# Seven buffers for the modulation weights of a two-block model, and their products spread two to a slot

**Profiler page.** One profiled execution on the slowest core, in us unless ns is written; L12 is line 12 of the kernel. 1 busy time (PEld: TensorE's weight loads), 2 busy tenths in 40 slices (PEclk: granted clock), 3 DMA queues, 4 the chain that ended last, 5 costly groups with the idle time before them and its releaser, 6 DMA issues.

```text
span 1453.5 us, 25105 instructions; the slowest of 8 cores (1423.6 to 1453.5 us)
## 1 busy us (share of the span) xinstructions
PE 1306.5 (90%) x10491; PEld 924.2 (64%) x10491; DVE 908.9 (63%) x1792; ACT 543.3 (37%) x1161; POOL 201.8 (14%) x168
## 2 busy tenths in 40 slices
PE   8989999998989999699999999999998878688875
PEld 5986776677878869577775788887853223134221
DVE  3796654567786859976455687864226664326763
ACT  4434312055445464352122555553122444202442
POOL 0540210010000015404001000000001233101231
PEclk8776899999999999799999999999799999989998
DMA  7340211088879744310002999998813999996995
GB/s 242 130 145 30 60 32 31 17 257 294 294 268 303 262 138 147 133 37 32 32 17 91 323 313 319 321 312 266 289 51 117 333 337 330 336 335 225 327 335 209
DMA packets 43055, 293.07 MB, mean 202 GB/s; under 512 B 5376, under 2 KB 5760, under 8 KB 8640
## 3 DMA queue, kind: packets, MB, share of 16 engines
q1 hardware_dynamic: 29696, 203.59, 42.0%
q0 software_dynamic: 11520, 83.89, 17.2%
q10 hardware_dynamic: 1728, 4.00, 1.0%
HBM read 291.33 MB, written 0.13 MB: 201 GB/s over the span
## 4 chain that ended last, share of the span: by engine, by line
PE 51%; DMA 21%; DVE 19%; ACT 4%; issue 3%; POOL 1%; POOLq 0%; DVEq 0%; SPq 0%; ACTq 0%
DMA sb<-in_experts,sb 12%; DMA ring<-in_w 8%; PE banks L985 7%; PE banks L793 7%; PE banks L548 5%; PE banks L972 4%; DVE sb L1397 3%; PE banks L852 3%; DVE sb L1141 3%; PE banks L563 2%; PE banks L710 2%; PE banks L615 2%; DVE sb L1169 2%; PE banks L2342 2%; PE banks L698 2%
## 5 line engine op out<-in xcount | busy, mean ns | idle before, releaser
L985 PE MATMUL banks<-ff_high,ff_hidden 128*128 128x512 f32 x512 | 176.9, 407 | 22.8 <-DVE ff_hidden L1074 22.8
L548 PE MATMUL banks<-sb 128*128 128x512 bf16 x522 | 160.8, 400 | 2.3 <-DVE sb L3103 1.3
L2680 DVE SCALAR_TENSOR_TENSOR sb<-sb,banks 128x1024 f32<-128x1024 f32 x80 | 97.7, 1221 | 101.3 <-DMA sb<-in_experts,sb 95.5
L2342 PE MATMUL banks<-sb 128*64 128x512 f32 x320 | 90.1, 643 | 62.7 <-ACT sb L2837 62.5
L972 PE MATMUL banks<-ff_high 128*128 128x256 f32 x496 | 140.1, 283 | 3.6 <-DVE ring_r L1058 3.6
L972 PE MATMUL banks<-hT_r,ff_high 128*128 128x256 f32 x496 | 139.1, 280 | 0.0
L972 PE MATMUL banks<-ff_high,ring_r 128*128 128x256 f32 x496 | 138.8, 280 | 0.0
L1058 DVE TENSOR_TENSOR ring_r<-ring,ff_high 128x1024 fp32r<-128x1024 f32 x64 | 78.2, 1222 | 88.0 <-ACT ff_high L1629 87.9
L1397 DVE SCALAR_TENSOR_TENSOR sb<-sb 128x1024 f32<-128x1024 f32 x112 | 131.8, 1219 | 0.4 <-DMA sb<-in_w_mod 0.4
L563 PE MATMUL banks<-mix_h,mix_w 128*128 128x256 f32 x608 | 121.0, 302 | 11.3 <-POOL ring_r L589 10.6
L985 PEld LDWEIGHTS banks<-ff_high,ff_hidden 128*128 128x128 f32 x512 | 98.9, 193 | 47.5 <-DVE ring_r L1062 26.2
(11 more groups left out here) (377 smaller groups left out, 2285.8 us busy)
## 6 DMA issues: line engine op xcount, KB each, us to landing
ring<-in_w SPq DMA_DIRECT2D x116, 1024.0 KB, 7.2
sb<-in_w_mod SPq DMA_DIRECT2D x48, 1024.0 KB, 9.5
sb<-in_w SPq DMA_DIRECT2D x23, 1024.0 KB, 18.7
sb<-in_post ACTq DMA_DIRECT2D x4, 512.0 KB, 4.7
sb<-in_ctx SPq DMA_DIRECT2D x2, 1024.0 KB, 17.6
sb<-in_ln SPq DMA_DIRECT2D x16, 128.0 KB, 7.1
sb<-in_c_rows ACTq DMA_DIRECT2D x3, 512.0 KB, 5.8
sb<-in_const SPq DMA_DIRECT2D x1, 1448.0 KB, 22.2
```

The costliest lines, as they stand in the source:

```text
L548: pe.matmul(k.psum[bank][:, :], k.zero[:, :], k.zero_row[:, :], start=True, stop=True)
L985: m = pe.matmul(ps[4 + 2 * tb + half][:, :], g[:, t], w, start=False, stop=False, skip_group_check=True)
L2342: m = pe.matmul(ps[ACC[1]][side(d), :], k.wcol[g % 2], v[:, D + d * HD2:D + (d + 1) * HD2], start=g == 0, stop=g == n_gathers - 1)
L2680: v.scalar_tensor_tensor(u, u, 1.0, k.banks[:, at * BANK:(at + 2) * BANK], ALU.mult, ALU.mult, accum_out=k.raw_a[:, g:g + 1]).then_inc(k.d ...
```

**Old kernel.**

| | before |
|---|---|
| time, median of 3 | 1448.62 us (1444.59 to 1458.72) |
| profiled execution | 1455.85 us, slowest core's span 1453.5 us |
| spans of the eight cores | 1423.6 to 1453.5 us |
| TensorE busy | 1306.5 us (90%) |
| VectorE busy | 908.9 us (63%) |
| ScalarE busy | 543.3 us (37%) |
| read from HBM, one core | 291.33 MB, 201 GB/s over the span |
| loads into the ring | 116 of 1024 KB, median 7.2 us from issue to landing |
| loads of modulation chunks | 48 of 1024 KB, median 9.5 us |
| modulation products | 112 on VectorE, 131.8 us busy, mean 1219 ns |

**Computes.**

```python
for l in range(2):                       # first block, x is 256 x 1024
    h = rms_norm(x, pre_mix_w[l])
    ...                                  # convolution, attention, gated delta rule, w_out
    h = rms_norm(x, pre_mlp_w[l])
    y = jnp.square(jax.nn.relu(h @ w_ff1[l])) @ w_ff2[l]      # 1024 -> 4096 -> 1024
    x = x + rms_norm(y, post_mlp_w[l])

silu_c, silu_ctx = jax.nn.silu(c), jax.nn.silu(c_ctx)         # second block
for i in range(2):
    ml = (silu_c @ w_mod[i] + b_mod[i])[:, None, :]           # w_mod[i] is 1024 x 6144
    mc = silu_ctx @ w_mod[i] + b_mod[i]
    sh1, sc1, g1, sh2, sc2, g2 = jnp.split(ml, 6, axis=-1)
    csh1, csc1, ... = jnp.split(mc, 6, axis=-1)
    hx = x * (1.0 + sc1) + sh1
    hc = ctx * (1.0 + csc1) + csh1
    ...                                  # i = 0: latent attention, i = 1: pooling
    x = _post_norm(x, y, g1, ...)
    x = _post_norm(x, _peer(x * (1.0 + sc2) + sh2, ...), g2, ...)
```

**Modification.** There are seven buffers for modulation chunks. Three lie where the three lay, one in memory that the mixer has left, and three behind the two product rows. Chunk n of a layer goes into buffer n modulo 7. Chunks 1 and 2, and then 0, 3 and 4, are fetched in the mixer, ahead of the ring loads of the feed-forward network; chunks 5 and 6 follow the second and the fourth of those ring loads. Inside the loop a chunk is fetched when the one seven before it has been read. In layer 0 the products of chunk 0 with the second row move from slot 0 to slot 3 of the group, so each slot has two products. The context is loaded in layer 1 alone. Two semaphores are merged with others, an unused buffer name goes, and a small tile (`diag_r`) moves.

```diff
+MOD_ALL, MOD_BUFFERS = KT * MOD_CHUNKS, 7
+MOD_EARLY = (1, 2)
+MOD_AFTER = ((0, 3, 4), (), (5,), (), (6,))
+
+def mod_row(lay, u):
+    return (u, 0) if u < MOD_CHUNKS else (0, 1) if lay == 0 else None
+
+def mod_freed(lay, chunk):
+    last = MOD_CHUNKS if lay == 0 and chunk % MOD_CHUNKS == 0 else chunk % MOD_CHUNKS
+    return MOD_BASE[lay] + chunk // MOD_CHUNKS * MOD_OPS[lay] + MOD_PAIR * (last + 1)
...
-    k.diag_r = shaped(at(18432, TB * P), TB, P)
+    k.diag_r = shaped(at(17440, TB * P), TB, P)
...
-    k.mod_in = [k.sb[:, k.ff_hi + SPLIT + i * SLOT:k.ff_hi + SPLIT + (i + 1) * SLOT] for i in range(MOD_CHUNKS)]
+    low = [k.ff_hi + SPLIT + i * SLOT for i in range(MOD_CHUNKS)] + [k.free + 18432]
+    high = [k.mod_at + MOD_PAIR * D + i * SLOT for i in range(MOD_BUFFERS - len(low))]
+    k.mod_in = [k.sb[:, i:i + SLOT] for i in low + high]
...
     def modulation(i, u):
-        if u < MOD_CHUNKS:
-            v.wait_ge(k.mod_loaded[u], i * 16 + lay * (16 * KT) + 16)
-            rows = 2 if u == 0 and lay == 0 else 1
-            for ctx in range(rows):
-                for tt in range(MOD_PAIR):
-                    col = i * MOD_PAIR + ((MOD_TILES if ctx else u * 16) + tt)
-                    w = k.mod_in[u][:, tt * D:(tt + 1) * D]
-                    product = w if ctx == rows - 1 else k.mod_product[tt]
-                    v.scalar_tensor_tensor(product, w, 1.0, k.c_rows[ctx], ALU.mult, ALU.mult,
-                                           accum_out=k.mod_raw[:, lay, bass.ds(col, 1)]).then_inc(k.mod_added, 1)
+        row = mod_row(lay, u)
+        if row is not None:
+            part, ctx = row
+            chunk = i * MOD_CHUNKS + part
+            b = chunk % MOD_BUFFERS
+            v.wait_ge(k.mod_loaded[b], mod_arrived(lay, chunk))
+            for tt in range(MOD_PAIR):
+                col = i * MOD_PAIR + ((MOD_TILES if ctx else part * 16) + tt)
+                w = k.mod_in[b][:, tt * D:(tt + 1) * D]
+                product = k.mod_product[tt] if (lay, u) == (0, 0) else w
+                v.scalar_tensor_tensor(product, w, 1.0, k.c_rows[ctx], ALU.mult, ALU.mult,
+                                       accum_out=k.mod_raw[:, lay, bass.ds(col, 1)]).then_inc(k.mod_added, 1)
...
             used(pos - RING, lay)
             load(pos % RING, base + pos)
+        k.J1.evac(sp, ("tyt", len(LEVELS) - 1, GRP - 1), lay)
+        for chunk in MOD_EARLY:
+            mod_load(lay, chunk)
+        sp.wait_ge(k.o_ready.sem, k.o_ready.at(None, lay))
+        for chunk in MOD_AFTER[0]:
+            mod_load(lay, chunk)
         for j in range(RING):
             used(STREAM.prior[("ff", 0, j)], lay)
             load(STREAM.ring("ff", j), base + (MIX_SLOTS + j))
-
-        sp.wait_ge(k.h_rstd.sem, k.h_rstd.at(4, lay))
-        for c in range(MOD_CHUNKS):
-            mod_load(c, lay * (KT * MOD_CHUNKS) + c)
-        sp.dma_start(k.ctx[:, :, :], k.dram["ctx"].rearrange("(t p) d -> p t d", p=P)).then_inc(k.ctx_loaded, 16)
+            for chunk in MOD_AFTER[1 + j]:
+                mod_load(lay, chunk)
+
+        if lay == DEPTH - 1:
+            sp.wait_ge(k.h_rstd.sem, k.h_rstd.at(4, lay))
+            sp.dma_start(k.ctx[:, :, :], k.dram["ctx"].rearrange("(t p) d -> p t d", p=P)).then_inc(k.ctx_loaded, 16)
         for i in range(0, FF_SLOTS // 4 - 1):
             for u in range(4):
                 sp.wait_ge(k.weights_used, STREAM.used("ff", u, lay) + i * 4)
                 load(STREAM.ring("ff", u), base + i * 4 + (MIX_SLOTS + 4 + u))
-                if u < MOD_CHUNKS:
-                    sp.wait_ge(k.mod_added, i * MOD_OPS[lay] + (MOD_BASE[lay] + MOD_PAIR * (u + 1 + (lay == 0))))
-                    mod_load(u, lay * (KT * MOD_CHUNKS) + i * MOD_CHUNKS + (MOD_CHUNKS + u))
+                chunk = i * MOD_CHUNKS + (u if 0 < u < MOD_CHUNKS else 0)
+                if u > 0 and chunk + MOD_BUFFERS < MOD_ALL:
+                    sp.wait_ge(k.mod_added, mod_freed(lay, chunk))
+                    mod_load(lay, chunk + MOD_BUFFERS)
```

More of the change, by code:

```diff
@@ L91, with mod_arrived @@
 MOD_BASE = (0, KT * MOD_OPS[0])
+MOD_ALL, MOD_BUFFERS = KT * MOD_CHUNKS, 7
[6 more added lines that the diff above has]
+    return MOD_BASE[lay] + chunk // MOD_CHUNKS * MOD_OPS[lay] + MOD_PAIR * (last + 1)
+def mod_arrived(lay, chunk):
+    b = chunk % MOD_BUFFERS
+    return 16 * (lay * len(range(b, MOD_ALL, MOD_BUFFERS)) + chunk // MOD_BUFFERS + 1)
 class Stream:
@@ L1217, in head @@
     def head(h):
-        wait(k.sc_exp, 2 * h + 2)
+        wait(k.sc_exp, TB * (2 * h + 2))
         st.link(v.reciprocal(k.rsum[:, 2 * h:2 * h + 2, :], k.ssum[:, 2 * h:2 * h + 2, :]))
@@ L1532, in exponentials @@
                                  accum_out=k.ssum[:, m_, qb:qb + 1])
-                m.then_inc(k.sc_exp2.sem if qb == 0 else k.sc_exp.sem, 1)
+                m.then_inc(k.sc_exp.sem, 1)
     def out_head(h):
@@ L1725, in used, with mod_load @@
         sp.wait_ge(k.weights_used, STREAM.used(seg, pos, lay))
-    def mod_load(c, g):
-        sp.dma_start(k.mod_in[c], k.dram["w_mod"][bass.ds(g, 1)].rearrange("a p n -> (a p) n")).then_inc(k.mod_loaded[c], 16)
+    def mod_load(lay, chunk):
+        b = chunk % MOD_BUFFERS
+        g = lay * MOD_ALL + chunk
+        sp.dma_start(k.mod_in[b], k.dram["w_mod"][bass.ds(g, 1)].rearrange("a p n -> (a p) n")).then_inc(k.mod_loaded[b], 16)
     for pos in range(RING):
@@ L1923, in plan_memory2 @@
     slot_at = {f"A{i}": i * SLOT for i in range(8)}
-    slot_at.update(H0=8 * SLOT, H1=9 * SLOT, K0=10 * SLOT)
+    slot_at.update(H0=8 * SLOT, K0=10 * SLOT)
     k.slots = {name: at(off, SLOT) for name, off in slot_at.items()}
@@ L2084, in pe_mla @@
     J, c, ps = k.J2, k.c, k.psum
-    pe.wait_ge(k.ctx_loaded, 16 * DEPTH)
+    pe.wait_ge(k.ctx_loaded, 16)
     pe_transpose(k, pe, J, "ct", k.ctx)
@@ L2108, in pe_mla @@
     pe_transpose(k, pe, J, "xt", k.x, k.x_done)
-    pe.wait_ge(k.own_loaded, 16)
+    pe.wait_ge(k.own_loaded, 32)
     b = J.give(pe, "own")
@@ L2510, in dve_mla @@
     v.tensor_scalar(k.zqn[0:T0, :], ps[b][0:T0, 0:QR], k.zr[0:T0, :], None, ALU.mult).then_inc(J.read["dve"], 1)
-    v.wait_ge(k.small_loaded, 16)
-    v.wait_ge(k.own_loaded, 16)
+    v.wait_ge(k.own_loaded, 32)
     b = J.take(v, "dve", "zt")
@@ L2909, in sp_second @@
             sp.dma_start(k.own, k.dram["own"]).then_inc(k.own_loaded, 16)
-            sp.dma_start(k.vec2, k.dram["vec2"]).then_inc(k.small_loaded, 16)
+            sp.dma_start(k.vec2, k.dram["vec2"]).then_inc(k.own_loaded, 16)
         if what == ("mla", 4):
@@ L2974, in build @@
         k.sc_max = sig("sc_max", NMAP)
-        k.sc_exp = sig("sc_exp", NMAP)
-        k.sc_exp2 = sig("sc_exp2", NMAP)
+        k.sc_exp = sig("sc_exp", TB * NMAP)
         k.attn_ready = sig("attn_ready", DH)
@@ L3027, in build @@
         k.own_loaded = sem("own_loaded")
-        k.small_loaded = sem("small_loaded")
         k.own_columns = sem("own_columns")
@@ L3064, in build @@
         k.gathered = [sem(f"gathered{b}") for b in range(len(GATHER_SLOTS))]
-        k.slot_loaded = {name: sem(f"loaded_{name}") for name in k.slots}
-        k.mod_loaded = [sem(f"mod_loaded{c}") for c in range(MOD_CHUNKS)]
+        k.slot_loaded = {name: sem(f"loaded_{name}") for name in k.slots if name != "H0"}
+        k.mod_loaded = [sem(f"mod_loaded{b}") for b in range(MOD_BUFFERS)]
         k.weights_loaded = [sem(f"weights_loaded{r}") for r in range(RING)]
```

**Predicted.** Layer 0's loop was bound by the chain through its heavy slot, afterwards by transfers. About 21 us from layer 0 and 3 from layer 1 make 24 us, from 1448.62 to 1425 us, range 1410 to 1442.

**Effect.** Change in run time: -1.0%.

| | before | after |
|---|---|---|
| time, median of 26 runs each | 1455.16 us (1439.28 to 1538.27) | 1443.63 us (1422.94 to 1525.41) |
| ratio | | 0.9899, 95% interval 0.9866 to 0.9932 |
| profiled execution | 1455.85 us | 1439.13 us |
| spans of the eight cores in it | 1423.6 to 1453.5 us, mean 1438.4 | 1407.5 to 1436.7 us, mean 1423.8 |

The kernel became 1.0% faster, 14.7 us of 1455.16 by the ratio. The ratio leaves disturbed executions out, the medians and ranges of the table do not. Forecast were 23.6 us, from 1448.62 to 1425.

A forecast was written before the change was run, and what follows sets the result against it.

The forecast's parts named there:

- the products in one slot are on the path: Layer 0 feed-forward: one slot in four chains ring load, four VectorE products, down product; halving takes 2.3 us off each group.
- the transfers would then set the pace at 23.3 us a group: Layer 0 loop: seven loads of 1.05 MB a group at 315 GB/s for 5.7 groups, 184 us for the layer.
- 3 were forecast: Layer 1: only 2.3 groups and the layer's start, free of three chunks, gain; together about 3 us.
- the 24 us reach the end because nothing else changes: Behind the layers: nothing changes there, so the whole 24 us from layers 0 and 1 show in the time.
- the start of the layer, free of three chunks, a gain: Start of layer 1: gains from being free of three chunks, inside the about 3 us for that layer.
- the time starts from 1448.62 us: Whole kernel: time before the change taken as 1448.62 us, from which the forecast went to 1425 us.
- The strongest way to the other side: Feed-forward loop: modulation loads hold ring loads past 7.5 us in three slots of four; 1455 us, no separate chance given.

**Why the prediction was right in its direction and missed in its size.**

- **That the products in one slot are on the path: right.** The prediction said that in layer 0, once in four slots, the chain runs through a ring load, four products on VectorE and the down product, and that halving the four gives about 21 us there with the rest of the change. The loop of layer 0 went from 200.9 to 181.2 us, 19.7 less (means of the cores; the 205 us from which the prediction counted are those of the slowest core). With three buffers and the products spread two to a slot it was 184.0 us; with seven buffers and the four products in one slot 190.2. The two do not add up (16.9 and 10.7, together 19.7): both shorten the same chain, and TensorE's own pace of 2.82 + 2.79 us a slot, 180 us for 32, is all but reached.
- **That the transfers would then set the pace at 23.3 us a group: off, by little.** The prediction had 184 us for the loop of layer 0 by 315 GB/s; it is 181.2, with TensorE busy for 178.72 of 181.50 us on the slowest core while the transfers move 274 GB/s. So TensorE sets the pace, at 22.6 us a group. Layer 1's loop gained 4.7 us, 3 were forecast.
- **That the 24 us reach the end because nothing else changes, with the start of the layer, free of three chunks, a gain: this step failed.** It priced the fetches' new place at nothing. The fetches went from behind the ring loads of the feed-forward network to ahead of them, in one queue. The trace after shows, on the slowest core, the first ring load landing 14.0 us after its issue instead of 6.8, and ScalarE waiting 5.64 us for it; the squares of the mixer's output stand behind that instruction in ScalarE's order, so norm, transposes and first up product all start later. The mean wait of the eight cores is 4.1 us in layer 0 and 3.2 in layer 1. The time from the end of the output projection to the loop rose from 12.9 us to 18.5 in layer 0 and 17.8 in layer 1: 10.5 us lost, of which the waits are 7.3; the rest goes with TensorE's clock, which fell at the heads (shown in the last section). With the three fetches moved behind the first two ring loads, and nothing else, it was 12.9 us again on every core, with the loops at 181.4 and 181.5 us; with three more fetches ahead of the ring load it was 28.5 and 28.1. The three chunks and the ring load land in the order of issue, 3.1 to 3.9 us apart. The Trainium skill, page "DMA: Bandwidth & Descriptors", section "Queues, rings and completion order", says that each DMA engine takes the descriptors of a ring in order; these landings agree with it.
- **That the time starts from 1448.62 us: off too.** Measured beside the change, the kernel before had a median of 1455.16 us. Of the 18.6 us between the 1425 of the forecast and the median of 1443.63, 6.5 lie there; the other 12.1 are gain that did not come.
- **The main cause of the measured 1.0%** is the sum of the two: by the profiles 24.4 us gained in the loops by the lighter slot and the buffers, 10.5 lost at their heads by the three fetches ahead of the ring load, 13.8 left before rounding, where the ratio gives 14.7. What follows the loops took 458.7 us, 460.9 before.
- **The strongest way to the other side was the right mechanism in the wrong place.** It had modulation loads hold back ring loads inside the loop. The median of all 116 ring loads from issue to landing stayed at 7.0 us (7.2 before), and inside the loop TensorE hardly waited; at the head a single load of 14.0 us was waited for at once.
- **What stays open:** the kernel with the three fetches behind the first two ring loads should be 10 us faster than the changed one by its sections. Two timings gave 0.9885 (0.9816 to 0.9954) and 0.9896 (0.9838 to 0.9955) of before, against 0.9904 (0.9871 to 0.9936) for the changed kernel on the chip of the second. The heads' loss is shown in the traces of all eight cores; its share in the time of the slowest core is not. The kernel before was profiled only once, and against that profile loops and heads show more than the times of three kernels do: 23 us where the ratio gives 17 (the three fetches moved), 19 where it gives 8 (three buffers, products spread), 6 where it gives no gain (seven buffers, products as before). Why is not known, and so the close fit of 13.8 to 14.7 may be luck in part.

**What to carry to other kernels.**

Before a prefetch into an idle stretch is called free, ask what is issued behind it in the same queue within the time that it needs to land, as the ring load was here: look up the next transfer with no slack, see which instruction waits for it, and what stands behind that instruction in its engine's order. Two remedies for one chain are worth less together than the sum, so price them against the engine that limits once the chain is gone. Count a gain in each section of the trace and on every core before trusting the end: the loops and heads of the changed kernel repeated to 2 us in a second profile here, while its time moved by 20 from one execution to another.

**What the runs showed of the hardware that had not been expected.**

In one execution the cores reach the same point at different times, and the granted clock of the first mixer differs with it. In the profile after, the first up loop began between 298.9 and 304.7 us on four cores, with a clock of 0.93 to 0.96 up to the output projection, and between 309.5 and 321.4 on the four others, with 0.83 to 0.84; before, it was likewise four and four (294.4 to 297.8 and 307.5 to 312.5). Which cores these are changed from profile to profile, and the 13 us (before) and 15 us (after) between the means of the two fours are as much as this change is worth.

The wait at the head differed by core too: 0.88 to 6.21 us in layer 0, with the same program on each. Why some cores' transfers came sooner was not tried.

That wait cost more than itself where TensorE idled for long. The 32 transposes behind it, on core 5 and then on core 6, and a window of core 5 (its granted clock is the number before the last two):

```profile
311.45 6.11 PE L559 MATMUL banks<-sb 128*128 128x128 f32 x32 [6.12 <-DVE sb L1073]
```

```profile
301.74 3.81 PE L559 MATMUL banks<-sb 128*128 128x128 f32 x32 [1.38 <-DVE sb L1073]
```

```profile
309.50:316.10 6.60, 4.65 (x22) 4.68 (x23) 2.46 (x5) 1.72 (x6) 2.34 (x4) 0.50 0.63 225
```

On core 5 ScalarE waited 5.64 us, TensorE sat idle for 6.12 us, and the granted clock was 0.50, its lower level of 1.2 GHz, from 309.5 to 316.1 us: the transposes took 6.11 us, and the head grew by 7.7 us, 2.1 more than the wait. On core 6 ScalarE waited 0.88 us, TensorE sat idle for 1.38 us, the clock stayed at 1.00, the transposes took 3.81 us as in the kernel before, and the head grew by 0.8 us.
